# Reading the sample states before a recurrence instead of after it, and updating them beside other products

## The edit

The samples' path is taken out of the loop behind the prompt's heads.

- POOL loads all eight states (`s_raw`) in layer 0, after the last value cache is used, and the first two a second time (`s_new`), into which the update will be written; it loads 2 and 3 when `upd` is done, 4 to 7 when `ho7` is done.
- Between the projections i and g PE reads the unchanged states: 64 products of q times the decay (`q_one`, made by DVE) with `s_raw`, the four heads j of a row at partitions 32j, then the sums q.k, then v and k of the samples as rows (`isT`, 16 products). DVE copies the result, PE turns it after g, and DVE adds (q.k) v.
- The samples' columns then stand beside the prompt's: `hn` is a product of 264 columns, and the norm, gate, high and low part of a head take one operation each for both. The root and reciprocal become Ln and Exp with scale -0.5 on ACT.
- POOL masks k by row (`k_masked`). `outer(b)` are 8 products of 8 rows that write k v of one sample into banks 4 to 7; DVE's `update(b)` adds it to the decayed state in one operation a head. `outer` 0 to 4 stand among the heads, 5 to 7 among the products of `out1` (`beside`); `outer(b)` waits for update b-1. DVE updates 0 to 3 before the gate loop and 4 to 7 in halves between the low parts of `out1`.
- `ho` and `hn` alternate, with `hn` two heads behind.
- The table is cleared after g, in pieces of 256 floats instead of 1024.
- ACT waits, ahead of the first copy of an `out1` tile, until four updated states are stored, and `out1` starts on a head's chunk as soon as its low part is made.

The diff, cut (removed lines stand in the code above):

```diff
         q_one = at(SC + 22976, 512).rearrange("p (h b n) -> p h b n", h=8, b=NB)
-        i_s = at(SC + 23488, D, NB)
+        sample_rows = at(SC + 23488, 512)
+        i_rows, k_rows = sample_rows[:, 0:256], sample_rows[:, 256:512]
+        o_rows_s = at(SC + 24000, 256)
+        s_raw = [split(at(SC + 14784 + 1024 * b, 1024), DC) for b in range(NB)]
+        s_new = [split(at(o_, 1024), DC) for o_ in (PERS + 3 * 2112, PERS + 3 * 2112 + 1024, PERS + 2 * 2112, PERS + 2 * 2112 + 1024,
+                                                    SC + 14784, SC + 15808, SC + 16832, SC + 17856)]
+        k_masked = at(SC + 2112, 2048).rearrange("p (b n) -> p b n", b=NB)
...
                 plan("down", 8)
-                plan("f", 8, "v"), plan("q", 8, "v"), plan("i", 8, "v"), plan("g", 8, "v")
-                plan("iT", 4), plan("isT", 2), plan("kT", 4), plan("att", 2, "v")
-                plan("upd", 8, "v"), plan("ho", 8), plan("hn", 8), plan("vB", 16, "v"), plan("hns", 1)
+                plan("f", 8, "v"), plan("q", 8, "v"), plan("i", 8, "v"), plan("isT", 1), plan("g", 8, "v")
+                plan("iT", 4), plan("kT", 4), plan("att", 2, "v"), plan("upd", 8, "v")
+                for h in range(8 + 2):
+                    if h < 8:
+                        plan(f"ho{h}", 1)
+                    if h >= 2:
+                        plan(f"hn{h - 2}", 1)
                 plan("out1", 8)
...
+                    pool.wait_ge(S("v_cache_used"), NB)
+                    for b in range(NB):
+                        g.dma_start(s_raw[b], a["state_hgrn"][0, b].rearrange("h k v -> k h v")) \
+                            .then_inc(S(f"state_loaded{b % 4}"), 16)
+                    for b in range(2):
+                        pool.wait_ge(S(f"state_loaded{b}"), 64)
+                        g.dma_start(s_new[b], a["state_hgrn"][0, b].rearrange("h k v -> k h v")) \
+                            .then_inc(S(f"state_loaded{b}"), 16)
...
-                                zeros.unsqueeze(1).broadcast_to([P, STEPS_MAX - NE, D])).then_inc(S("stored"), 16)
+                    g.memset(o_rows_s, 0.0)
...
+                    pool.wait_ge(S("hgrn_read"), 1)
+                    g.memset(att, 0.0).then_inc(S("hgrn_consts"), 1)
+                    pool.wait_ge(tile_done, done(n_of("g", 7)))
+                    g.dma_start(oe_rows[(NE + 1) * P:, :].rearrange("(p k) (s n) -> p (k s) n", p=P, n=256),
+                                zeros.unsqueeze(1).broadcast_to([P, 4 * (STEPS_MAX - NE), 256])).then_inc(S("stored"), 16)
+                    pool.wait_ge(tile_done, done(n_of("att", 1)))
+                    g.tensor_tensor(k_masked, k_rows.unsqueeze(1).broadcast_to([P, NB, 256]),
+                                    same_row.unsqueeze(2).broadcast_to([P, NB, 256]), ALU.mult).then_inc(S("k_masked"), 1)
...
+                    def load_h(b):
+                        g.dma_start(s_new[b], a["state_hgrn"][0, b].rearrange("h k v -> k h v")) \
...
+                    def store_h(b):
+                        pool.wait_ge(S("h_updated"), b + 1)
+                        if b >= 2:
+                            pool.wait_ge(S(f"state_stored{b % 2}"), 64 + 16 * (b // 2))
+                        g.dma_start(o["hgrn_sample"][0, b].rearrange("h k v -> k h v"), s_new[b]) \
+                            .then_inc(S(f"state_stored{b % 2}"), 16)
+
+                    pool.wait_ge(tile_done, done(n_of("upd", 7)))
+                    load_h(2), load_h(3)
                     pool.wait_ge(S("s4_ready"), 1)
                     g.dma_start(o["hgrn_prompt"][0, 0].rearrange("h k v -> k h v"), st[3]).then_inc(S("hgrn_stored"), 16)
-                    pool.wait_ge(tile_done, done(n_of("ho", 7)))
...
-
-                    load_h(0), load_h(1), load_h(2), load_h(3)
-                    for b in range(NB + 1):
-                        if b < NB:
-                            pool.wait_ge(S(f"state_loaded{b % 4}"), 32 + 16 * (b // 4 + 1))
-                            g.tensor_tensor(st[b % 4], st[b % 4], es[:, :, b:b + 1].broadcast_to([P, DC, P]), ALU.mult) \
...
+                    store_h(0), store_h(1)
+                    pool.wait_ge(tile_done, done(n_of("ho7")))
+                    for b in range(4):
+                        pool.wait_ge(S(f"state_loaded{b}"), 80)
+                        load_h(4 + b)
+                    for b in range(2, NB):
+                        store_h(b)
...
+                        if beside is not None:
+                            beside()
...
             project_split("i", D, token_hi, token_lo)
+            pe.wait_ge(S("qe_ready"), 1)
+            for b_ in range(4):
+                pe.wait_ge(S(f"state_loaded{b_}"), 64)
+            for b_ in range(NB):
+                for h in range(8):
+                    j, r = h % 4, h // 4
+                    last = mm(ps[32 * j:32 * j + NB, 5, r * P:(r + 1) * P], q_one[:, h, b_, :], s_raw[b_][:, h, :],
+                              start=(b_ == 0 and r == 0), stop=(b_ == NB - 1), skip_group_check=True)
+            last.then_inc(S("hgrn_read"), 1)
+            mm(split(ps[:, 7, 0:64], DC), ones, qk_s, start=True, stop=True)
+            b = take(n_of("isT"))
+            pe.wait_ge(empty["v"], emptied(n_of("i", 7))[1])
+            for x, col in ((I, 0), (K, 256)):
+                for h in range(8):
+                    j, r = h % 4, h // 4
+                    last = mm(b[32 * j:32 * j + NB, col + r * P:col + (r + 1) * P], x[:, h, TP:T], ident, start=True, stop=True)
+            last.then_inc(tile_done, 1)
             project_split("g", D, token_hi, token_lo)
...
+            pe.wait_ge(S("o_rows"), 2)
+            for r in range(2):
+                last = tr(ps[:, 6, r * P:(r + 1) * P], o_rows_s[:, r * P:(r + 1) * P], ident)
+            last.then_inc(S("o_turned"), 1)
...
+            pe.wait_ge(S("k_masked"), 1)
+
+            def outer(b_):
+
                 if b_:
-                    hgrn_read(b_ - 1)
-            hgrn_read(NB - 1)
-
...
-            project_split("out1", D, token_hi, token_lo)
+                    pe.wait_ge(S("h_updated"), b_)
+                for r in range(2):
+                    for j in range(4):
+                        last = mm(ps[:, 4 + j, r * P:(r + 1) * P], k_masked[32 * j:32 * j + NB, b_, r * P:(r + 1) * P],
+                                  i_rows[32 * j:32 * j + NB, r * P:(r + 1) * P], start=True, stop=True)
+                last.then_inc(S("outer_done"), 1)
+
+            pe.wait_ge(S("ho_samples"), 1)
+            outer(0)
...
+                if h >= 2:
+                    b = take(n_of(f"hn{h - 2}"))
+                    pe.wait_ge(S("ho_squares"), h)
+                    mm(b[:, 0:T], ones, HT[:, h - 2, :], start=True, stop=True).then_inc(tile_done, 1)
+                if h in (2, 4, 6):
+                    outer(h // 2)
+            outer(4)
+
+            steps_out = [0]
+
+            def beside_out1():
+
+                steps_out[0] += 1
+                if steps_out[0] in (2, 4, 6):
+                    outer(4 + steps_out[0] // 2)
+
+            project_split("out1", D, token_hi, token_lo, parts_of("out1"), beside=beside_out1)
+            pe.wait_ge(S("h_updated"), NB)
             square_sums(7)
             attention(1, 7, 8)
...
+            b = tile(n_of("isT"))
+            for j in range(4):
+                last = f(sample_rows[32 * j:32 * j + NB, :], b[32 * j:32 * j + NB, :], ACT.Copy)
+            last.then_inc(empty["a"], 1)
...
+            for h in range(8 + 2):
+                if h < 8:
+                    b = tile(n_of(f"ho{h}"))
+                    f(HT[:, h, 0:TP], b[:, 0:TP], ACT.Square).then_inc(S("ho_squares"), 1)
+                    f(E[:, h, 0:TP], b[:, 0:TP], ACT.Copy).then_inc(empty["a"], 1)
+                if h >= 2:
+                    b = tile(n_of(f"hn{h - 2}"))
+                    f(BC[:, h - 2, :], b[:, 0:T], ACT.Ln, bias=eps_c, scale=1.0 / P).then_inc(empty["a"], 1)
+            first_hi("out1")
+            act.wait_ge(empty["a"], emptied(n_of("hn7"))[1])
+            for h in range(8 + 2):
+                if h < 8:
+                    f(BC[:, h, :], BC[:, h, :], ACT.Exp, scale=-0.5).then_inc(S("e_ready"), 1)
+                if h >= 2:
+                    act.wait_ge(S("ho_gated"), h - 1)
+                    f(x_hi[:, h - 2, :], E[:, h - 2, :], ACT.Copy).then_inc(S("x_hi_made"), 1)
+            for i in range(2):
+                act.wait_ge(S(f"state_stored{i}"), 96)
             block_out("out1")
             attention(1, 7, 8)
...
             dve.wait_ge(S("activated"), FC + 2 * DC)
-            v.tensor_copy(q_one.rearrange("p h b n -> p h (b n)")[:, :, 0:64:9], Q[:, :, TP:T])
+            dve.wait_ge(S("es_ready"), 1)
+            TT(q_one.rearrange("p h b n -> p h (b n)")[:, :, 0:64:9], Q[:, :, TP:T], es, ALU.mult)
+            TT(qk_s, Q[:, :, TP:T], K[:, :, TP:T], ALU.mult).then_inc(S("qe_ready"), 1)
...
+            dve.wait_ge(S("hgrn_read"), 1)
+            for j in range(4):
```

(42 more changed lines are left out.)

130 lines of the change are left out of this document (24 added, 106 removed).

## The program it belongs to

```
q, f, i, g = jnp.split(h @ w_in, 4, axis=-1)
fg = lb + (1.0 - lb) * sigmoid(f)
qh = silu(q); kh = 1.0 - fg; lf = log(fg); vh = i
o, s_new = gla_chunked(qh, kh, vh, lf, s0)
o = group_rmsnorm(o, c_norm, C_HEADS) * silu(g)
return o @ w_out, s_new
```

## Where the time went without the edit

| | us |
|---|---|
| median of 3 runs | 2221.5 (2217.35 to 2221.54) |
| the profiled execution, its own time | 2215.14 |
| its span, first to last instruction | 2213.4 |
| PE busy | 2029.7 (92%) |
| DVE busy | 1517.7 (69%) |
| ACT busy | 1211.9 (55%) |
| POOL busy | 132.8 (6%) |

### Profiler output for the unedited kernel

How to read it: one execution, slowest core, us unless ns; L and a number is a source line. 1 busy time by engine, 2 the same in 40 slices (tenths; PEclk the granted TensorE clock), 3 DMA queues, 4 the chain that set the end, 5 groups by cost and what they waited for, 6 DMA issues and landing times.

```text
span 2213.4 us, 29790 instructions
## 1 busy us (share of the span) xinstructions
PE 2029.7 (92%) x10660; PEld 1657.5 (75%) x10660; DVE 1517.7 (69%) x2173; ACT 1211.9 (55%) x1597; POOL 132.8 (6%) x160
## 2 busy tenths in 40 slices
PE   7999998888899978988885999999999999999993
PEld 6774646857899878848574888888888888888882
DVE  2413744473666456394724999999999999999994
ACT  3321213423544444404233888888888787888883
POOL 2000310000000000140100000000000000000001
PEclk9999997988999998768886999999999999999996
DMA  6324764454355464245624999999999999999991
GB/s 159 118 95 150 221 209 186 147 190 163 123 173 179 164 247 153 89 130 209 210 103 167 381 376 377 374 376 379 372 379 370 383 363 389 367 388 374 379 369 68
DMA packets 234941, 556.03 MB, mean 251 GB/s; under 512 B 10534, under 2 KB 13826, under 8 KB 234854
## 3 DMA queue, kind: packets, MB, share of 16 engines
q1 hardware_dynamic: 213422, 474.87, 59.9%
q0 software_dynamic: 21440, 80.07, 10.5%
HBM read 525.38 MB, written 29.62 MB: 251 GB/s over the span
## 4 chain that ended last, share of the span: by engine, by line
PE 81%; DVE 10%; DMA 4%; ACT 2%; issue 2%; POOL 1%; DVEq 0%; ACTq 0%; POOLq 0%
PE banks L1328 9%; PE banks L1330 9%; PE banks L1329 9%; PE banks L795 6%; PE banks L796 6%; PE banks L797 6%; PE banks L763 5%; PE banks L827 5%; PE banks L1321 5%; PE banks L1319 5%; PE banks L1320 5%; PE banks L847 2%; PE banks L1338 1%; DVE arena L1998 1%; DVE weight_parts L1712 1%
## 5 line engine op out<-in xcount | busy, mean ns | idle before, releaser
L2315 DVE TENSOR_TENSOR weight_parts<-arena,weight_parts 128x1024 fp32r<-128x1024 f32 x672 | 800.2, 1223 | 64.1 <-ACT weight_parts L1662 32.9
L1662 ACT ACTIVATE weight_parts<-arena 128x1024 fp32r<-128x1024 f32 x672 | 701.0, 1061 | 140.9 <-PE banks L1330 89.8
L1328 PE MATMUL banks<-weight_parts,token_parts 128*128 128x512 f32 x896 | 356.1, 397 | 6.3 <-DVE weight_parts L2315 6.3
L1330 PE MATMUL banks<-weight_parts,token_parts 128*128 128x512 f32 x896 | 350.1, 391 | 0.0
L1329 PE MATMUL banks<-weight_parts,token_parts 128*128 128x512 f32 x896 | 349.5, 390 | 0.0
L795 PE MATMUL banks<-token_parts,weight_parts 128*128 128x264 f32 x992 | 297.4, 300 | 53.4 <-DVE token_parts L1756 22.7
L1365 ACT ACTIVATE weight_parts<-arena 128x1024 fp32r<-128x1024 f32 (+1 forms) x158 | 161.8, 1034 | 251.4 <-PE banks L797 180.2
L796 PE MATMUL banks<-token_parts,weight_parts 128*128 128x264 f32 x992 | 291.8, 294 | 0.0
L797 PE MATMUL banks<-token_parts,weight_parts 128*128 128x264 f32 x992 | 291.4, 294 | 0.0
L1712 DVE TENSOR_TENSOR weight_parts<-arena,weight_parts 128x1024 fp32r<-128x1024 f32 (+1 forms) x158 | 185.5, 1196 | 146.0 <-ACT weight_parts L1365 145.8
L795 PEld LDWEIGHTS banks<-token_parts,weight_parts 128*128 128x128 f32 x992 | 197.4, 199 | 59.2 <-issue 29.0
(11 more groups left out here) (439 smaller groups left out, 2441.2 us busy)
## 6 DMA issues: line engine op xcount, KB each, us to landing
arena<-in_moe_w_gate SPq DMA_DIRECT2D x112, 1024.0 KB, 7.6
arena<-in_moe_w_up SPq DMA_DIRECT2D x112, 1024.0 KB, 7.9
arena<-in_moe_w_down SPq DMA_DIRECT2D x112, 1024.0 KB, 7.4
arena<-in_ev_w_in SPq DMA_DIRECT2D x18, 1024.0 KB, 5.0
arena<-in_cache_mem_k POOLq DMA_DIRECT2D x16, 1024.0 KB, 5.4
arena<-in_cache_mem_v POOLq DMA_DIRECT2D x16, 1024.0 KB, 5.4
arena<-in_od_w_in SPq DMA_DIRECT2D x16, 1024.0 KB, 5.8
arena<-in_ffn_w_gate SPq DMA_DIRECT2D x10, 1024.0 KB, 5.1
```

The lines of the kernel that those rows point to most:

```text
L1328: mm(out, xh, hi[:, cols], start=(c == 0), stop=False)
L1330: last = mm(out, xl, hi[:, cols], start=False, stop=(c == DC - 1))
L1662: f(wr_[:, q % QRING, 0, :], quarter(q), ACT.Copy).then_inc(S("hi_made"), 1)
L2315: TT(wr_[:, q % QRING, 1, :], quarter(q), wr_[:, q % QRING, 0, :].bitcast(F32), ALU.subtract) \
```

## A guess before measuring

DVE's samples' loop behind g and the table's clearing at f were taken as the path; 5.1 + 49.4 - 5.7 - 0.5 - 0.2 - 10.1 = 38.0 us gained, giving 2183.5 us by the median, range 2171 to 2203.

## Timing with the edit

The edit saved 1.7% of the run time.

The changed kernel takes 2182.49 us (median of 4 runs, 2181.25 to 2183.43) against 2219.85 us of the kernel before, run beside it (2217.35 to 2221.54; the 2221.5 given earlier is the median of the first three of these four). The ratio is 0.9834, with a 95% interval of 0.9818 to 0.9849: 37.4 us faster. The profiled execution took 2181.70 us with a span of 2180.1, so between the two traces there are 33.3 us of span. The trace of before was one of the quicker executions of its kernel (2215.14), which accounts for the 4 us between the two differences.

A forecast was written before the change was run, and what follows sets the result against it.

The forecast's parts named there:

- the last sum's end: Among the heads behind g: eight heads, eight norm sums and outer(1) to outer(3) end 46.4 us after g's end.
- the tail: Between the last norm sum and `out1`: Ln, table load, Exp, DVE's two operations, high part and low part, 4.9 us.
- Part 1, the table leaves f: In f: weights no longer wait beside the table's clearing, DVE's L2094 starts sooner; gain 5.1 us, bounds 0 and 6.9.
- Part 2, the reads: Between i and g: 64 reads 4.2 us, `isT` 1.1, sums q.k and turned tiles 0.2 each; loss 5.7, bounds 4 and 32.
- Rival 3: Between i and g: the reads don't overlap, 32 us instead of 5.3, time 2210; chance 7%.
- Part 2, the first loads: Beside layer 0's attention output and dense layer: ten state loads share with weight blocks; loss 0.5 us, bounds 0 and 5.
- Part 3: From g's end to `out1`'s first product: 51.3 us instead of 100.7, gain 49.4.
- Part 4: In `out1`: a stall of 6.5 us for `outer(5)` and three outers, 3.6 us; 35.0 us instead of 24.9, loss 10.1.
- Rival 1: Among the heads behind g: the clock stays up, `out1` starts at about 41, another 10 us gained, 2173; chance 15%.
- Rival 2: Behind g: the table mildly delays the states, state 3 at 71 us, `out1` at 82, time 2215; chance 13%.
- Rival 4: POOL's queue behind g: table lands 134 us after g, `out1` at about 150, slower than before, 2282; chance 5%.
- Rival 5: DVE's part of the samples' work is as long as before, only placed elsewhere; chance 4%.

The follow-up runs named there:

- run without groups: Changed kernel with a read's four heads all at output partitions 0 to 7 and an outer's four products all at input partitions 0 to 7: 2199.60 us.
- the filler: Six unread products before the first head: on the changed kernel 2183.40 us; on the kernel with loads spread and table in eight transfers 2165.32 us.

## Review

### Why the prediction held, step by step

**The time** of 2183.5 us by the median lies 1 us from the measured 2182.49. Its sum of 38.0 us is matched by the difference of the medians, 37.4, but not by the traces, 33.3, and not term by term. The mechanism of the large term, g's end to `out1`, was right; that the sum came out so close is luck. Against the sum, the first loads and the reads are 7.2 and 0.3 worse, f to i 2.1 and the untouched rest 2.4 (the scatter of single traces), and g to `out1` and `out1` itself 3.4 and 3.9 better. Four small slips in the working change nothing: the last sum's end adds up to 46.3 and not 46.4, the four steps of the tail to 4.2 and not 4.9 (measured 4.8), the turned tiles' 0.2 us stands in parts 2 and 3 both, and three outers at a quarter of 3.2 us would save 2.7 and not 2.6.

**Part 1, the table leaves f.** Expected 5.1. As a change by itself it is worth 4.7 us of time; in the three traces of the changed kernel's program up to there 3.0, 4.8 and 5.2 showed.

**Part 2, the reads.** Expected 4.2 + 1.1 + 0.4 us for the reads, the samples' rows, the sums and the turning. The chain of after has them:

```profile
882.92 3.61 PE banks L1195 x128
886.53 0.37 PE banks L1198 x2
886.89 1.03 PE banks L1204 x32
```

The estimate of 0.066 us a product from the earlier trace rows was 0.056 in fact. Together they are 5.0 of the 6.2 us that this stretch lost; the rest lies at the start of i's second half, at a clock that is low for longer (0.5), and in g's first quarter (0.5). Rival 3, no overlap, would have cost the 14.1 us of the run without groups, not the 25.5 of the earlier trace rows: most of the difference was the low clock, at which eight such products took 3.58 us in before's loop, against 1.91 at full clock.

**Part 2, the first loads.** This is the step that failed: "Blocks there take 5.1 us of a period of 5.8 but two are in flight, so I put down 0.5, bounds 0 and 5." Measured: 7.7 us, outside the bounds; spreading the loads gives 5.6 back. The mistake is the thought that a block which shares the engines merely takes its share longer. Eight transfers stood in POOL's queue at once, two more joined them 15 us later, and while the block was under way SP's queue had 29% of the engines. One block is late by 10 us then, and two slots cover less than that.

**Part 3.** Expected 51.3 us from g to `out1`, measured 48.1. The heads started at 16.3 (17.1), the last sum ended at 43.3 (46.4), the tail was 4.8 (4.9), with the table load before Exp of 1.28 us, as in the earlier trace rows. Outers were 0.73 to 1.24 us instead of 1.7. States 2 and 3 were to have landed at 30 to 35 us; DVE got state 2 at 36.6, and PE's wait was 0.94. "Just in time" was right for the wait and hid something: without the table the stretch is 5.3 us shorter (42.8). In three kernels with the table behind g it is 48.1, 49.2 and 49.7, in the two with the table elsewhere and no filler 42.8 and 42.8. A state that comes late costs more than the wait that the trace puts down to it. In the kernel with only the loads spread PE waited 4.45 us there, and the clock, which had come back to 1.00, was at a mean of 0.55 over the 5.8 us of work behind that wait; with the filler the wait ate all that the clock had given. In after itself the clock stayed low for longer (last section) and the wait was short for that reason, but the place was the state's: with the clock back after 14 us, or never down, the update started 36.9 and 36.3 us after g, and `out1` no sooner than in after. A short wait only says how close the second limit lies behind the first.

**Part 4.** Expected 10.1 us more in `out1`, measured 6.2. The stall was to be 6.5 us, since DVE would come to the update late; it was 1.75. `out1`'s first two quarters ran at a low clock and took 9.2 us, not 6.2, so PE came later, and DVE finished its fifth update at 10.9 us instead of 12.7. The outers took 0.73 each instead of 1.2.

**The rivals.** Rival 1 (clock up among the heads, 10 us) was a true mechanism: the filler brought the clock to 1.00 and, once the states came in time, gave 7.8 us. Its condition was wrong: an `outer` of 0.73 us doesn't bridge the gap, which was still 2.4 us. Rival 2 (table delays the states) happened, to 37 us after g and not to 71. Rival 4, the slower side, did not: the table in pieces of 1 KB took 31.9 us behind g and 33.1 at the place where it stood before, against 33.5 in pieces of 4 KB there. Rival 5 fell with the loop.

### What to carry to other kernels

A load that is moved earlier "because the queue is free there" is paid for by whatever transfer is in flight at that moment: give each its own trigger, one per block of work, rather than issuing the lot. The same 8 MB in one transfer cost 4.7 us at f, and 5.3 us behind g of which the next projection gave back some, and nothing that can be measured in eight, unless two stand where the next weights are being fetched. And where an engine's wait is short but the clock drops behind it, the wait is the smaller part of the price: fill it, but look first at what the faster engine will run into.

### What the runs showed of the hardware that was not expected

- Two queues do not share the DMA engines' time evenly: 72.9% for POOL's with transfers of 512 KB in packets of 3.6 KB on average, 29.2% for SP's with blocks of 1 MB in packets of 2.0 KB.
- Small float32 products with 8 input rows overlap across row groups by 2.8 (0.73 against 2.05 us for eight), those with 8 output rows by 3.8 (3.7 against 14.1 us for 64).
- After the same gap of 2.4 us the clock stayed low for 13 to 14 us in three kernels (table back at f, in pieces, loads spread) and for 20 us in the changed one, with PE busy without a pause in each case (in pieces 21.7 us of work at a mean of 0.69, in after 22.0 at 0.54). In the run without groups the gap was 1.1 us and the clock low for 3.4. What decides it these runs don't show. Each is one trace, and between two traces of the same program the clock differed too (f, above), so the 20 us may be this one execution's. Behind g it cost nothing in the changed kernel, since the state came last.
- Executions of different kernels whose programs are the same up to that point reach layer 0's attention output at 528 to 533 us, and what lies outside the stretches of the table takes 1715 to 1725 us in them. So single traces can be compared by stage, to some 2 us, but not by their ends.
